# Reordering ScalarE, VectorE and the load queue where a seven-product FFN passes from its first half to its second

**Profiler page.** How to read it: one execution, slowest core, us unless ns; L and a number is a source line. 1 busy time by engine, 2 the same in 40 slices (tenths; PEclk the granted TensorE clock), 3 DMA queues, 4 the chain that set the end, 5 groups by cost and what they waited for, 6 DMA issues and landing times.

```text
span 1100.4 us, 21376 instructions; the slowest of 8 cores (1096.3 to 1100.4 us)
## 1 busy us (share of the span) xinstructions
PE 1075.0 (98%) x8791; PEld 1041.3 (95%) x8791; DVE 604.5 (55%) x1339; ACT 415.5 (38%) x860; POOL 525.6 (48%) x386
## 2 busy tenths in 40 slices
PE   5999999999999999999999999999999999999997
PEld 5999999999999999998999999999877899899997
DVE  4686454454444535538787788982378962222202
ACT  5762333333333333334243434642643452220001
POOL 1167676776776776769789879622010000000000
PEclk8999999999999999999999999999999999999999
DMA  7111133234143143155744451149056357979860
GB/s 214 46 44 54 59 107 112 71 116 117 58 142 91 59 145 88 64 161 202 249 158 134 135 174 40 42 127 260 16 186 198 100 182 231 301 231 284 296 246 21
DMA packets 130771, 152.99 MB, mean 139 GB/s; under 512 B 4488, under 2 KB 109517, under 8 KB 129138
## 3 DMA queue, kind: packets, MB, share of 16 engines
q1 hardware_dynamic: 130081, 146.82, 43.4%
q0 software_dynamic: 448, 4.72, 1.3%
q10 hardware_dynamic: 146, 0.09, 0.0%
HBM read 131.12 MB, written 19.57 MB: 137 GB/s over the span
## 4 chain that ended last, share of the span: by engine, by line
PE 89%; DVE 6%; DMA 2%; ACT 1%; POOL 1%; issue 1%; SPq 0%; DVEq 0%; POOLq 0%; ACTq 0%
PE ps L869 12%; PE ps L864 12%; PE ps L868 12%; PE ps L2145 7%; PE ps L943 5%; PE ps L946 5%; PE ps L947 5%; PE ps L2022 4%; PE ps L2161 4%; PE ps L1767 2%; PE ps L1678 2%; PE ps L824 1%; PE ps L828 1%; PE ps L827 1%; PE ps L1845 1%; DVE x_res L1195 1%
## 5 line engine op out<-in xcount | busy, mean ns | idle before, releaser
L864 PE MATMUL ps<-op_hi_S,home_hi 128*128 128x258 f32 x640 | 180.8, 282 | 1.3 <-ACT st_copy L1039 1.3
L869 PE MATMUL ps<-op_hi_S,home_lo 128*128 128x258 f32 x640 | 181.1, 283 | 0.0
L868 PE MATMUL ps<-op_lo_S,home_hi 128*128 128x258 f32 x640 | 180.1, 281 | 0.0
L943 PE MATMUL ps<-g_hi,home_hi 128*128 128x258 f32 x560 | 159.0, 284 | 2.3 <-issue 2.0
L946 PE MATMUL ps<-g_lo,home_hi 128*128 128x258 f32 x560 | 158.7, 283 | 0.0
L947 PE MATMUL ps<-g_hi,home_lo 128*128 128x258 f32 x560 | 158.6, 283 | 0.0
L1146 DVE TENSOR_TENSOR ps<-st_copy,ps 128x258 f32<-128x258 f32 x120 | 50.6, 429 | 185.8 <-PE ps L869 173.2
L869 PE MATMUL ps<-op_hi_A,home_lo 128*128 128x258 f32 x480 | 135.7, 283 | 0.0
L864 PE MATMUL ps<-op_hi_A,home_hi 128*128 128x258 f32 x480 | 135.5, 282 | 0.0
L868 PE MATMUL ps<-op_lo_A,home_hi 128*128 128x258 f32 x480 | 135.4, 282 | 0.0
L1216 POOL TENSOR_TENSOR home_lo<-home_v,home_hi 128x512 fp32r<-128x512 f32 x80 | 106.5, 1343 | 34.5 <-ACT home_hi L954 34.5
(11 more groups left out here) (418 smaller groups left out, 2437.8 us busy)
## 6 DMA issues: line engine op xcount, KB each, us to landing
g_v<-g_keep SPq DMA_DIRECT2D x35, 516.0 KB, 3.9
g_keep<-st SPq DMA_DIRECT2D x10, 1290.0 KB, 6.9
f_raw<-in_ffn_w_gate SPq DMA_DIRECT2D x22, 512.0 KB, 4.5
f_raw<-in_ffn_w_up SPq DMA_DIRECT2D x22, 512.0 KB, 5.2
ring_b<-in_ffn_w_gate SPq DMA_DIRECT2D x11, 1024.0 KB, 6.9
ring_b<-in_ffn_w_up SPq DMA_DIRECT2D x11, 1024.0 KB, 9.0
ring_b<-in_ffn_w_down SPq DMA_DIRECT2D x11, 1024.0 KB, 6.7
f_raw<-in_ffn_w_down SPq DMA_DIRECT2D x12, 512.0 KB, 4.6
```

The costliest lines, as they stand in the source:

```text
L864: mm = pe.matmul(out, w, xhi[:, k, q], start=self.STARTS[unit] and k == 0, stop=False, skip_group_check=True)
L868: pe.matmul(out, w, xlo[:, k, q], start=False, stop=False, skip_group_check=True)
L869: mm = pe.matmul(out, lo, xhi[:, k, q], start=False, stop=self.STOPS[unit] and k == KH - 1, skip_group_check=True)
L943: mm = pe.matmul(out, whi, xhi, start=(p in self.SPAN_STARTS and i == 0), stop=False, skip_group_check=True)
```

**Timings so far.**

- median of 3 runs: 1108.1 us (1104.65 to 1154.37)
- the profiled execution: 1102.33 us; span of its slowest core, core 5: 1100.4 us
- spans of the 8 cores: 1096.3 to 1100.4 us
- TensorE busy: 1075.0 us, 98% of the span, 8791 matmuls
- VectorE, ScalarE, GpSimd busy: 55%, 38%, 48%
- share of TensorE in the chain that ended last: 89%

**Reference program.**

```python
def swiglu_ffn(x, g, w_gate, w_up, w_down):
    h = rmsnorm(x, g)
    return (jax.nn.silu(h @ w_gate) * (h @ w_up)) @ w_down
xp = xp + 0.5 * swiglu_ffn(xp, ffn1_norm[l], ffn1_w_gate[l], ffn1_w_up[l], ffn1_w_down[l])
```

**Change tried.** In the last chunk ScalarE does the second part's copy and silu ahead of the first span's two weight splits, and the second-stage silus ahead of the split of operand 1 and two more weight splits. VectorE does each of the first span's operand splits later: operand 0 behind the up sums, operand 1 behind the gating, operands 2 to 6 inside products 0 to 3. The sums S1, S2 and S4 of the last pair move from product 0 to products 1 and 2. The first two weight loads no longer wait for the store of the pair before.

```diff
@@ -765,11 +765,11 @@
                 def weights(q, i, r):
                     sp.dma_start(span_raw[i][:, r:r + 1, :], self.wd[:, bass.ds(4 * q + 2 * STAGED[0] + 2 * i + r, 1), :]).then_inc(w_landed[r], 16)
                 def first_operands():
-                    sp.wait_ge(self.stored, 16 + 16 * (2 * self.N_STAGED - 1))
                     sp.wait_ge(*self.product_done(self.LAST, 1, self.GATE1, 1))
                     weights(0, 1, 0)
                     sp.wait_ge(*self.sum_done(self.LAST, 1, self.W_T4))
                     weights(0, 0, 0)
+                    sp.wait_ge(self.stored, 16 + 16 * (2 * self.N_STAGED - 1))
                     operand(0, 0)
                     weights(0, 1, 1)
                     sp.wait_ge(*self.low_done(self.LAST, 1, self.UP2))
@@ -1042,17 +1042,14 @@
                         act.activation(st_silu[s][:, :], ps[:, 6 + s, 0:QW], ACT.Silu).then_inc(self.acted, 1)
                     part(0)
                     silu_first(0)
+                    part(1)
+                    silu_first(1)
                     if end:
                         span_high(0, 0)
                         span_high(0, 1)
-                    part(1)
-                    silu_first(1)
                     after, ca = (g + 1, 0) if c else (g, 1)
                     if end:
                         operand_high(0, 0)
-                        operand_high(0, 1)
-                        span_high(0, 2)
-                        span_high(0, 3)
                     else:
                         self.direct_high(act, after, ca, self.GATE1)
                         self.direct_high(act, after, ca, self.GATE2)
@@ -1060,6 +1057,9 @@
                         act.wait_ge(*self.event(g, c, "gate_second%d" % s))
                         act.activation(st_copy[:, s, :], ps[:, 2 + s, 0:QW], ACT.Silu).then_inc(self.acted, 1)
                     if end:
+                        operand_high(0, 1)
+                        span_high(0, 2)
+                        span_high(0, 3)
                         operand_high(0, 2)
                         for m in range(4, 6):
                             span_high(0, m)
@@ -1130,6 +1130,7 @@
                     dve.wait_ge(*self.operand_at(self.operand_split, q, p))
                     dve.tensor_tensor(g_lo[p][:, :, :], g_v[p][:, :, :], g_hi[p][:, :, :].bitcast(F32),
                                       ALU.subtract).then_inc(self.operand_low, 1)
+                SUMS_AT = [(1, 7), (2, 3), (2, 7)]
                 def second_sum(g, n):
                     name, out, a, b, op, known = (("S1", 0, 0, 2, ALU.add, "gated_first1"), ("S2", 1, 1, 0, ALU.subtract, "S1"),
                                                   ("S4", 4, 3, 1, ALU.add, "S2"))[n]
@@ -1153,15 +1154,13 @@
                         evict("gate_first_sum%d" % s, V[s], st_copy[:, s, :], W[s], ALU.add, *waits)
                     for s in range(2):
                         evict("gate_first%d" % s, V[s], V[s], rs_first[s], ALU.mult, self.event(g, c, "gate_first_sum%d" % s))
-                    if end:
-                        operand_low(0, 0)
                     for s in range(2):
                         evict("up_second_sum%d" % s, V[s], st_copy7[:, s, :], X[s], ALU.add,
                               self.product_done(g, c, self.W_T1, s), self.act_done(g, c, "silu_first%d" % s))
                     for s in range(2):
                         evict("up_second%d" % s, V[s], V[s], rs_second[s], ALU.mult, self.event(g, c, "up_second_sum%d" % s))
                     if end:
-                        operand_low(0, 1)
+                        operand_low(0, 0)
                     for s in range(2):
                         evict("gate_second_sum%d" % s, W[s], parts[s], Z[s], ALU.add, self.product_done(g, c, self.W_T4, s))
                         evict("gate_second%d" % s, W[s], W[s], rs_second[s], ALU.mult, self.event(g, c, "gate_second_sum%d" % s))
@@ -1174,7 +1173,7 @@
                     for s in range(2):
                         evict("gated_first%d" % s, first[:, s * QW:(s + 1) * QW], Z[s], silus[s], ALU.mult, self.event(g, c, "up_first%d" % s))
                     if end:
-                        operand_low(0, 2)
+                        operand_low(0, 1)
                     if c == 0:
                         evict("S3", st[:, 2, :], st[:, 1, :], st[:, 0, :], ALU.subtract, self.event(g, 0, "gated_first1"))
                     elif not end:
@@ -1184,7 +1183,9 @@
                     last = q == SPANS - 1
                     for p in range(7):
                         for j in range(8):
-                            if j == 4 and p < 4:
+                            if q == 0 and (j == 4 and p < 4 or (p, j) == (3, 6)):
+                                operand_low(q, p + (3 if j == 6 else 2))
+                            elif j == 4 and p < 4:
                                 operand_low(q, p + 3)
                             elif j == 4 and not last:
                                 operand_low(q + 1, p - 4)
@@ -1194,8 +1195,8 @@
                             x = x_res[:, m0 + j // 2, c0:c0 + QW]
                             dve.scalar_tensor_tensor(out=x, in0=ps[:, self.SPAN_BANKS[j], 0:QW], scalar=0.5, in1=x,
                                                      op0=ALU.mult, op1=ALU.add).then_inc(self.added, 1)
-                            if q == 0 and p == 0 and j in (3, 5, 7):
-                                second_sum(self.LAST, (j - 3) // 2)
+                            if q == 0 and (p, j) in SUMS_AT:
+                                second_sum(self.LAST, SUMS_AT.index((p, j)))
                             if last and p >= 4 and j % 2:
                                 self.nxt.low(dve, p - 4, j // 2)
                 def down_add(i, mb, tt, bank):
```

**Estimate beforehand.** The prediction took TensorE to bound the whole kernel. From the 5.5 us at the seam it subtracted 1.2 and 1.3, a net gain of 3 us, and forecast 1103.0 us, from 1097.0 to 1108.0.

**Effect.** Change in run time: +0.56%.

The changed kernel takes 1111.47 us (median of 6 runs, 1110.81 to 1112.84); beside it the kernel before took 1106.25 us. The ratio is 1.0056, with a 95% interval from 1.0042 to 1.0069: 0.56% slower, about 6 us.

The account below looks back on a forecast made before the run.

Parts of the forecast that it names:

- A gain of at most 5.5 us at the seam: Where the last staged chunk hands over to the first span: 47 missing matmuls from 490 to 510, about 5.5 us.
- The granted clock: Behind the first span product: 0.66 from 505 to 510 should hardly dip, giving back some 1.9 us more.
- A wait of 1.2 us for GpSimd's weights at the fourth product: First span: weights ready only at 519.9, TensorE there at about 518.7, so it waits 1.2 us.
- The sums end at about 523, so store and loads come some 6 us later: Last pair's sums end at about 523, not 517.5; span two's operands and weights, behind the store, come some 6 us later.
- That VectorE would then hold back banks for only 1 to 2 us: VectorE, taking span two's late operands in program order, may hold back banks for 1 to 2 us.
- The term: The 1.3 us subtracted from the gain, beside VectorE's holding back banks for 1 to 2 us.
- The one rival that the prediction named for this: Late store starves the second span's first products by over 25 us, kernel 1130 us or more; slower by over 2%: 0.02.

**Why the prediction was wrong.**

The prediction was 1103.0 us, a gain of some 3 us; the kernel became 6 us slower. (Taken from the median of 1108.1 us that it had, a gain of 3 us would give 1105.1; the forecast counts from about 1106.) The main cause: the last pair's three sums were moved behind later adds. The last store waits for them, and the loads of the second span stand behind that store in one queue, so they come too late: on all eight cores the store starts 23.1 us behind the first span product, instead of 12.3 us with the sums in their old place and all else of the change kept. With the three sums alone put back the kernel took 1101.51 us against 1104.22 before (ratio 0.9973, interval 0.9959 to 0.9987), and with the sums left late but all the early loads of the second span issued ahead of the store it took 1101.55 us (ratio 0.9977, interval 0.9966 to 0.9989).

- **A gain of at most 5.5 us at the seam: right.** 170 matmuls ran from 490 to 510 instead of 122, worth 5.7 us. The first span product was expected at about 501.5 and started at 500.31 (498.70 on core 5, whose trace the forecast had read). The granted clock, 0.66 from 505 to 510 before, is 1.00 over the whole stretch.
- **A wait of 1.2 us for GpSimd's weights at the fourth product: too pessimistic.** GpSimd ended these splits at 517.63, not 519.9, as TensorE came to that product, and TensorE's only wait in it was 0.26 us, for a bank.
- **The sums end at about 523, so store and loads come some 6 us later: right as a time in the trace.** The last sum ended at 523.4 and the queue slipped by 5.9 us. But TensorE had moved too, and for what it waits for, the slip was larger (below).
- **That VectorE would then hold back banks for only 1 to 2 us: this is the step that failed.** The mechanism was named; its size was wrong by a factor of about nine. The term was 1.3 us, and from 520 to 560 the loss was 102 matmuls, 12.1 us. TensorE waited 9.9 us there, 7.10 of them in one piece, and behind that piece it ran at half its clock for some 3 us. The one rival that the prediction named for this, the same late loads costing over 25 us, was about twice too large.

Three things made the term large. First, there was little slack to use up. In the kernel before, VectorE took up its split of that operand 0.1 to 1.4 us after ScalarE had ended its own, over the eight cores, and on four of them ScalarE had itself waited for the load (0.38 us on core 5, with its split at 531.50). The prediction never looked at these rows. Second, both ends moved. The prediction has TensorE some 5 us earlier where it reckons GpSimd's weights, but it counts the slip of the loads against the old times of TensorE, as 6 us. With the new seam and the sums in their old place the store starts 12.3 us behind the first span product; 23.1 is 10.8 us later, and the median span of cores 4 to 7 rose from 1095.6 to 1106.4 us, also by 10.8. At the old seam it was alike: with only the sums moved in the kernel before, the store started 8.8 to 10.8 us later against the first span product, and the median span was 1109.7 us against 1099.4. So the slip was paid for nearly microsecond by microsecond. Third, the load slip has two chains. With operands 0 and 1 ahead of the store the median span of cores 4 to 7 fell only from 1106.4 to 1102.8 us, as ScalarE then waited 13.23 us for the second span's weights; with the first two weight loads ahead as well it fell to 1099.9, and GpSimd then waited 5.51 us for the last two.

The clock took its part. After the 7.10 us wait the granted clock was 0.77 from 530 to 545, and matmuls started 0.21 us apart, not 0.12, as at 1.2 instead of 2.4 GHz. The Trainium skill, "TensorE: Matmul & The Clock Gate", Part 1, says that the clock is throttled by default and that activity releases it; these rows agree, as the matmuls behind 544.11 are 0.12 us apart again. The long wait was thus paid for twice, the second time with about 1.1 us (an estimate: twelve matmuls at some 0.09 us more), while behind the waits of 0.26 to 0.55 us, and of 1.70 us, the matmuls went on 0.12 us apart.

The queue explains why a store that nobody waits for at this place could do this. The operands of the second span need nothing from it: they are read from pairs stored long before. They stood behind it only because one sequencer issues both and waited for VectorE's last sum. In the changed kernel the store landed 7.0 us after its issue, the projection weights after 11.9, and the first two weight loads reached ScalarE only at 542.44. In the kernel before the same burst took nearly as long (the operands 13.5 us, 14.2 with the change), so what the change moved is mainly when it begins; how much of the rest is shared transfers was not measured by itself. The Trainium skill, "DMA: Bandwidth & Descriptors", section "Queues, rings and completion order", says that each DMA engine takes the descriptors of one ring in order, though a later one may finish its write before an earlier one. Here the store, the projection weights, the first operand and the two weight loads landed in the order of issue, which fits the order of the ring.

**What to carry to other kernels.**

When an instruction is moved later because its result is not needed soon, follow its result to the queue that waits for it: everything behind that wait in program order slips too, whether or not it depends on it. Before calling such a slip harmless, read the slack from the profile of before: how long what is loaded lies ready before the engine that holds up the rest takes it (here 0.1 to 1.4 us). Count the slip in the time of the engine that sets the end: what that engine gains by the same change is added to it. Issue what is needed first ahead of the wait: here a store that started 28.6 us behind the first span product then cost nothing that the runs show.

**What the runs showed of the hardware.**

Loads in a large burst land far later than most. The operand load of 516 KB, issued at 524.32 behind a store of 1290 KB and weights of 1152 KB, reached ScalarE at 538.45, 14.1 us later; the median of such loads in the trace of the kernel before is 3.9 us. In these 14.1 us the DMA engines were busy 0.95 of the time at 247 GB/s; at that rate the 2958 KB of the store, the weights and the operand itself take about 12 us (an estimate from these figures), so most of the delay is the transfers ahead of it. The kernel before had the same burst, and its operands took 13.5 us there.

A wait of 2.36 us was followed by a lower clock in one run: with operands and first weights ahead of the store, matmuls behind it started 0.21 us apart from 547.6 to 550.8. After the 2.05 us wait of the kernel before they were 0.21 us apart too, and after the 1.70 us wait of the changed kernel they went on 0.12 us apart.

```profile
546.72 0.39 PE L949 MATMUL ps<-g_hi,home_hi 128*128 128x258 f32 x1 [2.36 <-DVE x_res L1202]
```
